# Two modulation parts move from beside the fourth mixer to beside the third

## The chip, the cores and the metric

The kernel runs on one core of one Trainium2 chip. The metric is the device time of one execution in microseconds (us); lower is better. Shown are the median of three runs and one execution that the hardware profiler recorded.

## The reference, cut to what matters

One inference step of a two-layer decoder trunk over 520 tokens (512 of a prompt, 8 of a sample group with a state of their own). In each layer, `mod` gives six vectors of 1024 per token group, which scale and shift the two norms and gate the two residual adds; four token mixers work on one input projection, each branch is projected and gated, and the sum goes through an output projection; a SwiGLU feed-forward block follows.

```python
def _block(x, c, st, pos, lb, p):
    mod = jax.nn.silu(c) @ p['ada_w'] + p['ada_b']
    sh1, sc1, g1, sh2, sc2, g2 = jnp.split(mod[:, None, :], 6, axis=-1)
    h = _rmsnorm(x, p['norm_mix_w']) * (1.0 + sc1) + sh1
    mix, new_st = _mixer(h, st, pos, lb, p)
    x = x + g1 * mix
    h = _rmsnorm(x, p['norm_ffn_w']) * (1.0 + sc2) + sh2
    gu = h @ p['w_gate_up']
    x = x + g2 * ((jax.nn.silu(gu[..., :D_FF]) * gu[..., D_FF:]) @ p['w_down'])
    return x, new_st
...
    # in _mixer, for the branches of the four mixers
    gates = jax.nn.sigmoid(proj[..., OFF_GATE:])
    for n, y_b in enumerate((y_rw, y_ret, y_gdn, y_hg)):
        term = gates[..., n * D_MODEL:(n + 1) * D_MODEL] * (y_b @ p['w_branch'][n])
        merged = term if merged is None else merged + term
```

## The kernel before, in words

All engines run hand-written programs that walk the same plan, a list made by `plan_layer` once for a layer. The four mixers stand in it in the order HG (HGRN2), RW (RWKV-7), GD (gated DeltaNet), RT (retention), each cut into stages: 19, 28, 26 and 11. `GIVEN[n][i]` says how many of the large tasks listed beside mixer n follow its stage i in the plan. Large tasks are

- `proj`: one of the eight 128-column tiles of a mixer's input projection, a product with 520 tokens in 48 matmuls (`large`, L828: eight blocks of the inner dimension, three products of rounded halves, two halves of the tokens);
- `gate`: such a product for a tile of a branch's gate, and four matmuls (eight records) of the branch output Y with `w_branch` (L862): two products;
- `ada`: half of one modulation part. Two weight tiles, four matmuls with 32 output columns each (L878). ScalarE copies the result (`take_modulation`, L1435);
- `turn`: eight small matmuls that gather two such halves (L894); VectorE transposes the result and adds the bias into `MOD` (`modulation`, L2424, L2428).

A part is two `ada` and one `turn`. Beside HG stand the projections of RW; beside RW those of GD and the gates of HG; beside GD the gates of RW and the projections of RT; beside RT the gates of GD. The gates of RT follow at the end. `with_modulation` puts the parts of mixer n before and between the last 2 x `PARTS_BESIDE[n]` of its tasks, as ada, task, ada, task, turn.

On TensorE a mixer stage issues small matmuls behind waits for operands (`operands`). Before each wait `fill` issues up to `FILL_AT[n][i]` steps of the large tasks in order, a step being a matmul of `large` or of a branch product (an ada has eight steps, a turn two). A task may begin only if it brings TensorE at most two products ahead of those that the plan has reached (`may_start`), a gate of branch n only when mixer n is through. What the plan then demands and is not done, `finish` issues to its end, with no waits of the mixer between. Products alternate between two PSUM banks; `bank` waits until the product before the last has been evacuated from its bank: a projection, an ada and a gate's first product by ScalarE (L1715, L1435, L1725), a gate's branch product and a turn by VectorE (L2481, L2424), each at its place in its own program, which follows the order of the plan.

Weights come as tiles of 512 KB into a ring of four (SP's queue, L705), in the order of use, but for a tile that follows an ada, which is loaded ahead of that ada's two tiles. A load waits until the last user of its slot is through. Every tile but those of an ada is split into a rounded half and a rest: the first by ScalarE (L1461, `round_weights`, at a place in the plan two tiles ahead) or POOL (L749), the second by POOL (L753).

The stages that matter here: GD's 12 and 18 broadcast rows and 13 and 19 compute scores (L1294, L1039), 14 and 15, 20 and 21 invert blocks (`inverse`: L1082, L1086, L1096, L1100), 16, 17, 22 and 23 are the chunks 0 to 3 (`chunk`: L1127, L1137, L1149, then the outputs L1161 and L1163, and the samples' sums L1111), 24 and 25 the branch's RMS norm (`rms_out`: sums L1015, ScalarE L1507 and L1509, VectorE L2097 to L2109, which writes Y). RT's 0 and 1 are rotations (L1015), 2 transposes to tokens (L1026, copied by VectorE at L1927), 3 and 6 scores (L1039), 4, 5, 7 and 8 the chunks 0 to 3, 9 and 10 its RMS norm, with Y written at L2106. After the last chunk of a mixer ScalarE sets a mark (L1471), for which VectorE's squares (L2097) wait, and stores the states.

Of the kernel before, what the change touches and what calls it, by code (L numbers as in the profile page):

```python
# [54 lines left out]
HG, RW, GD, RT = range(4)  # L55
# [5 lines left out]
def columns(*named):  # L61

    at, out = 0, {}
    for name, n in named:
# [27 lines left out]
AT_TILE = {("proj", 2, 2): 8, ("proj", 3, 6): 5, ("gate", 2, 0): 5, ("gate", 1, 7): 5}  # L92
AT_BANK = {("ada", 0, 18): 18, ("proj", 1, 2): 18, ("proj", 2, 0): 12}

PARTS_BESIDE = {HG: 4, RW: 2, GD: 0, RT: 2}

DIAGONAL = 5
GIVEN = {HG: [1, 1, 4, 1, 1, 0, 2, 0, 3, 0, 0, 2, 0, 1, 1, 0, 1, 2, 0],
         RW: [1, 1, 1, 2, 2, 1, 1, 1, 1, 1, 1, 1, 1, 0, 1, 0, 1, 0, 1, 1, 0, 0, 2, 0, 0, 1, 1, 0],
         GD: [1, 1, 0, 1, 0, 1, 1, 1, 1, 1, 0, 1, 0, 0, 1, 0, 1, 1, 0, 0, 0, 1, 1, 1, 1, 0],  # L100
         RT: [1, 3, 1, 4, 1, 0, 0, 1, 1, 2, 0]}
FILL_AT = {HG: [22, 22, 30, 46, 30, 30, 30, 38, 30, 30, 14, 30, 30, 0, 8, 8, 8, 30, 26],
           RW: [30, 30, 26, 18, 14, 30, 14, 22, 30, 38, 46, 26, 30, 48, 46, 24, 12, 32, 8, 30, 22, 12, 12, 4, 8, 30, 22, 30],
           GD: [38, 8, 10, 30, 46, 38, 30, 30, 34, 30, 34, 30, 42, 34, 8, 12, 0, 8, 14, 30, 16, 4, 8, 16, 30, 6],
# [6 lines left out]
def plan_layer():  # L111


    def gates(n):
        return [("gate", n, m) for m in range(KT)]

    def project(n):
        return [("proj", n, m) for m in range(8)] + ([("beta", n, 0)] if n == GD else [])

    def with_modulation(n, tasks):  # L120


        m = N_ADA_FIRST + ADA_STEP * sum(PARTS_BESIDE[x] for x in range(n))
        first = len(tasks) - 2 * PARTS_BESIDE[n]
        out = tasks[:first]
# [4 lines left out]

    assert N_ADA_FIRST + sum(PARTS_BESIDE.values()) * ADA_STEP == N_ADA
    beside = {HG: project(RW), RW: project(GD) + gates(HG), GD: gates(RW) + project(RT), RT: gates(GD)}
# [2572 lines left out]
```

## Time and profile before

| | before |
|---|---|
| median of 3 runs | 2399.49 us (2397.66 to 2406.66) |
| profiled execution | 2394.43 us, span from first to last instruction 2392.7 us |
| mean granted TensorE clock | 0.973 |
| TensorE busy, matmuls (PE) | 2268.9 us, 95% |
| TensorE busy, weight loads (PEld, beside PE) | 2106.5 us, 88% |
| VectorE (DVE) | 1041.6 us, 44% |
| POOL | 987.5 us, 41% |
| ScalarE (ACT) | 691.6 us, 29% |
| read from HBM | 219 MB, 96 GB/s with what is written |

Matmuls overlap, so busy times of TensorE's groups add up to more than the time they take; what a matmul costs is read from the start of one to the start of the next. Layer 0 takes the first half of the span, layer 1 the second.

### The profile page before, as it was taken

The page shows a single profiled execution, that of the slowest core. Times are in us where ns is not written, and L with a number is a line of the kernel's source. Part 1 is how long each engine was busy: PE and PEld are TensorE (multiplying, and loading weights), DVE is VectorE, ACT ScalarE, POOL GpSimd, SP SyncE. Part 2 cuts the span into 40 slices and gives each one's busy share as a digit, 9 for nine tenths or more (in the row PEclk, how much of TensorE's full clock was granted, in tenths as well). Part 3 has the DMA queues.
Part 4 walks back from the last instruction along what each step waited for, and adds up shares of the span by engine and source line. Part 5 has one row for each costly group of instructions (what it writes and reads, how often), then busy time and mean ns, then how long its engine had stood idle before and what let it go on. Part 6 is the DMA issues. An engine that isn't in the chain of part 4 may idle for free. (4 is left out here: it accounts for less than half of the span.)

```text
span 2392.7 us, 47012 instructions
## 1 busy us (share of the span) xinstructions
PE 2268.9 (95%) x20560; PEld 2106.5 (88%) x20560; DVE 1041.6 (44%) x1520; ACT 691.6 (29%) x885; POOL 987.5 (41%) x1166
## 2 busy tenths in 40 slices
PE   6989988999999999999989899799899999999997
PEld 3978977988889999999978699679888899999997
DVE  4174766674553512111133756766564444121112
ACT  3435221311323322222234352232121333222221
POOL 1532421352544545554544243124434554555553
PEclk8999989899999999999999999999999999999999
DMA  7332121111333243322233322211123232222222
GB/s 282 126 132 81 63 99 64 45 63 45 129 116 112 70 139 130 106 95 89 89 137 134 119 78 79 71 66 63 45 99 115 99 116 70 93 93 89 89 93 77
DMA packets 68460, 233.41 MB, mean 98 GB/s; under 512 B 10784, under 2 KB 11296, under 8 KB 67872
## 3 DMA queue, kind: packets, MB, share of 16 engines
q1 hardware_dynamic: 61344, 214.88, 25.9%
q10 hardware_dynamic: 6912, 15.53, 1.8%
q8 instruction: 162, 2.65, 0.4%
q14 instruction: 42, 0.34, 0.0%
HBM read 219.03 MB, written 11.35 MB: 96 GB/s over the span
## 5 line engine op out<-in xcount | busy, mean ns | idle before, releaser
L753 POOL TENSOR_TENSOR ring_lo<-ring,w_hi 128x256 fp32r<-128x256 f32 x1104 | 887.4, 834 | 1111.7 <-ACT w_hi L1461 1055.9
L828 PE MATMUL gm<-H_hi,ring_lo 128*128 128x260 f32 x3328 | 697.0, 291 | 11.0 <-POOL ring_lo L753 4.4
L828 PE MATMUL gm<-H_lo,w_hi 128*128 128x260 f32 x3328 | 685.7, 287 | 0.0
L828 PE MATMUL gm<-H_hi,w_hi 128*128 128x260 f32 x3328 | 681.8, 286 | 1.3 <-issue 1.3
L828 PEld LDWEIGHTS gm<-H_hi,ring_lo 128*128 128x128 f32 x3328 | 522.5, 191 | 46.0 <-issue 13.7
L828 PEld LDWEIGHTS gm<-H_lo,w_hi 128*128 128x128 f32 x3328 | 519.8, 190 | 6.9 <-issue 5.1
L828 PEld LDWEIGHTS gm<-H_hi,w_hi 128*128 128x128 f32 x3328 | 518.9, 190 | 7.0 <-issue 5.9
L1461 ACT ACTIVATE w_hi<-ring 128x1024 fp32r<-128x1024 f32 x256 | 270.3, 1056 | 454.1 <-PE gm L828 174.7
L1373 PE MATMUL gm<-AF_hi,ring_lo 128*128 128x260 f32 x704 | 142.1, 283 | 2.2 <-DVE AF_lo L2504 2.2
L2509 DVE TENSOR_TENSOR AT<-gm,GT 128x520 f32<-128x520 f32 x44 | 30.8, 700 | 255.3 <-ACT GT L1768 255.3
L1373 PE MATMUL gm<-AF_hi,w_hi 128*128 128x260 f32 x704 | 141.5, 282 | 0.0
L1373 PE MATMUL gm<-AF_lo,w_hi 128*128 128x260 f32 x704 | 141.3, 282 | 0.0
L2439 DVE TENSOR_SCALAR Y<-gm,MOD 128x520 f32<-128x520 f32 x32 | 24.3, 759 | 267.3 <-PE gm L1373 220.2
L775 POOL TENSOR_TENSOR X<-X,GT 128x520 f32<-128x520 f32 x32 | 54.6, 1706 | 201.4 <-DVE GT L2481 201.4
L1725 ACT ACTIVATE GT<-gm 128x520 f32<-128x520 f32 x64 | 38.7, 604 | 313.9 <-PE gm L828 309.6
L862 PE MATMUL gm<-Y,WB 128*128 128x260 f32 x512 | 123.3, 383 | 1.1 <-DVE Y L2106 1.1
L1373 PEld LDWEIGHTS gm<-AF_hi,ring_lo 128*128 128x128 f32 x704 | 108.3, 188 | 2.6 <-DVE AF_lo L2504 2.6
L1373 PEld LDWEIGHTS gm<-AF_lo,w_hi 128*128 128x128 f32 x704 | 108.6, 188 | 0.0
L1373 PEld LDWEIGHTS gm<-AF_hi,w_hi 128*128 128x128 f32 x704 | 108.3, 188 | 0.0
L2481 DVE SCALAR_TENSOR_TENSOR GT<-GT,gm 128x520 f32<-128x520 f32 x48 | 33.4, 697 | 166.3 <-PE gm L862 141.8
L862 PEld LDWEIGHTS gm<-Y,WB 128*128 128x128 f32 x512 | 92.2, 189 | 12.8 <-DVE Y L2106 1.5
L2513 DVE TENSOR_TENSOR AT<-gm,AT 128x520 f32<-128x520 f32 x44 | 30.8, 700 | 121.3 <-PE gm L828 118.3
(399 smaller groups left out, 2810.8 us busy)
## 6 DMA issues: line engine op xcount, KB each, us to landing
ring<-wall SPq DMA_DIRECT2D x372, 512.0 KB, 3.3
WB<-wbranch SPq DMA_DIRECT2D x32, 256.0 KB, 3.8
xsave<-X SPq DMA_DIRECT2D x2, 2080.0 KB, 12.8
X<-xsave ACTq DMA_DIRECT2D x8, 520.0 KB, 5.4
arena<-states ACTq DMA_DIRECT2D x8, 512.0 KB, 4.4
sst<-arena ACTq DMA_DIRECT2D x8, 512.0 KB, 2.7
X<-xt SPq DMA_DIRECT2D x1, 2080.0 KB, 12.1
y<-H SPq DMA_DIRECT2D x4, 520.0 KB, 2.7
```

The source lines that it names most:

```text
L753: ins = pool.tensor_tensor(ring_lo[:, SLOT[i], k], ring[:, SLOT[i], k], hi[:, k].bitcast(F32), ALU.subtract)
L775: pool.tensor_tensor(MG[:, m, :], MG[:, m, :], GT[:, :], ALU.add).then_inc(gate_used, 1)
L828: ins = pe.matmul(out[:, hf, 0:HALF], w[a][:, k, :], src[b][:, k, HALF * hf:HALF * (hf + 1)], start=first and a == "lo", stop=last and a == b)
L862: ins = pe.matmul(out[:, hf, 0:HALF], WB[:, m // 2 % 2, m % 2, k, :], Y[:, k, HALF * hf:HALF * (hf + 1)], start=k == 0, stop=k == 1)
L1373: ins = pe.matmul(out[:, hf, 0:HALF], w[a][:, i % 8, :], AF_parts[b][:, f, HALF * hf:HALF * (hf + 1)], start=f == 0 and a == "lo", stop=f ...
L1461: act.activation(w_hi[:, j % 2], ring[:, SLOT[splits[j][0]]], ACT.Copy).then_inc(hi_made, 1)
L1725: act.activation(h2(GT[:, :]), src, ACT.Tanh, scale=0.5).then_inc(done, 1)
L2439: step(ts(h2(WR), src, MOD[:, at + m, 0:1], None, MUL))
L2481: taken(stt(h2(GT[:, :]), h2(GT[:, :]), 1.0, src, ADD, MUL), done)
L2509: taken(tt(h2(AT[:, f % 2, :]), src, h2(GT[:, :]), MUL), done)
L2513: taken(tt(h2(AT[:, f % 2, :]), src, h2(AT[:, f % 2, :]), MUL), done)
```

## The change

Two of the eight modulation parts of a layer are computed beside GD instead of RT. The plan's counts follow: the last four projection tasks of GD's list get four ada and two turns between them, and the entries of `GIVEN` for the stages 21 to 24 of GD and 2, 3, 4, 8 and 9 of RT change with them. The ada results of GD's parts are kept in another buffer (`AD[GD]`, the place of GD's v, in place of `AD[RT]`), which the kernel has already. `FILL_AT` and everything else stay.

```diff
-PARTS_BESIDE = {HG: 4, RW: 2, GD: 0, RT: 2}
+PARTS_BESIDE = {HG: 4, RW: 2, GD: 2, RT: 0}
...
-         GD: [1, 1, 0, 1, 0, 1, 1, 1, 1, 1, 0, 1, 0, 0, 1, 0, 1, 1, 0, 0, 0, 1, 1, 1, 1, 0],
-         RT: [1, 3, 1, 4, 1, 0, 0, 1, 1, 2, 0]}
+         GD: [1, 1, 0, 1, 0, 1, 1, 1, 1, 1, 0, 1, 0, 0, 1, 0, 1, 1, 0, 0, 0, 2, 3, 2, 3, 0],
+         RT: [1, 3, 0, 2, 0, 0, 0, 1, 0, 1, 0]}
```

## Rows read from the trace of the kernel before

**Rows 1.** Stretches: length, then busy us (instructions) by engine, PEclk, DMA share, GB/s.

```profile
566.00:606.00 40.00, 38.56 (x379) 33.30 (x380) 25.98 (x36) 9.54 (x14) 12.50 (x13) 1.00 0.20 72
640.00:706.00 66.00, 64.03 (x481) 51.24 (x481) 37.32 (x42) 19.61 (x26) 28.24 (x27) 1.00 0.39 134
1739.00:1779.00 40.00, 38.05 (x378) 32.80 (x378) 26.37 (x36) 9.54 (x14) 12.53 (x13) 1.00 0.20 69
```

**Rows 2.** TensorE's groups by line: count, busy us, mean ns, idle before.

```profile
L878 PE MATMUL gm<-ring,CS 128*32 128x512 f32 x320 | 44.2, 625 | 2.0 <-DVE X L2478 2.0
...
L894 PE MATMUL gm<-arena,PICK 128*32 128x128 f32 x192 | 7.7, 279 | 1.9 <-ACT arena L1435 1.2 <-ACT GT L1725 0.7
```

**Rows 3.** VectorE's timeline, a turn in RT: start us, duration us, instruction.

```profile
698.05 0.32 DVE L2424 STREAM_TRANSPOSE MT<-gm 128x128 f32<-128x128 f32 x1
698.40 1.04 DVE L2428 TENSOR_TENSOR MOD<-MT,PR 128x36 f32<-128x36 f32 x1
```

**Rows 4.** TensorE's timeline, GD's second inverse; in brackets the idle time before.

```profile
570.71 0.69 PE L1082 MATMUL mx<-arena 32*32 32x32 f32 x32 [0.52 <-DVE arena L2369]
...
573.43 0.21 PE L1086 MATMUL mx<-arena 32*32 32x32 f32 x1
...
575.55 1.14 PE L1096 MATMUL mx<-arena 64*64 64x64 f32 x16 [0.74 <-DVE arena L1999]
```

**Rows 5.** ScalarE's timeline, the same stretch.

```profile
571.45 0.79 ACT L1495 ACTIVATE arena<-mx 32x256 f32<-32x256 f32 x2 [6.71 <-PE mx L1082]
576.79 0.59 ACT L1500 ACTIVATE arena<-mx 64x512 f32<-64x512 f32 x1 [4.56 <-PE mx L1096]
```

**Rows 6.** Timelines of ScalarE, VectorE and TensorE: a load wait; GD's RMS sums.

```profile
643.63 1.06 ACT L1461 ACTIVATE w_hi<-ring 128x1024 fp32r<-128x1024 f32 x1 [2.65 <-DMA ring<-wall]
...
601.23 0.18 ACT L1471 ACTIVATE mark<-CN 4x1 f32<-4x1 f32 x1
...
604.02 1.41 DVE L2097 TENSOR_TENSOR arena<-arena 128x1040 f32<-128x1040 f32 x1
...
605.48 2.02 PE L1015 MATMUL mx<-arena,CN 128*128 128x260 f32 x8
```

**Rows 7.** Timelines of TensorE and VectorE: gates' branch products; RT's copies to tokens.

```profile
615.99 1.91 PE L862 MATMUL gm<-Y,WB 128*128 128x260 f32 x8
617.55 0.59 PE L828 MATMUL gm<-H_hi,ring_lo 128*128 128x260 f32 x2
...
640.17 1.91 PE L862 MATMUL gm<-Y,WB 128*128 128x260 f32 x8
642.02 1.06 PE L878 MATMUL gm<-ring,CS 128*32 128x512 f32 x8
...
646.06 2.47 DVE L1927 COPY arena<-mx 128x1024 f32<-128x1024 f32 x2
```

**Rows 8.** Timelines of TensorE and ScalarE, the end of RT.

```profile
691.11 1.92 PE L1015 MATMUL mx<-arena,CN 128*128 128x260 f32 x8
...
697.27 0.64 PE L894 MATMUL gm<-arena,PICK 128*32 128x128 f32 x16 [0.35 <-ACT GT L1725]
...
704.63 2.02 PE L862 MATMUL gm<-Y,WB 128*128 128x260 f32 x8 [0.56 <-DVE Y L2106]
...
696.62 0.60 ACT L1725 ACTIVATE GT<-gm 128x520 f32<-128x520 f32 x1
```

**Rows 9.** Stretches of 2 us with a lower granted clock, and one without matmuls.

```profile
542.00:544.00 2.00, 1.42 (x8) 1.41 (x7) 0.42 (x1) 0.00 (x0) 0.00 (x0) 0.50 0.00 0
...
174.00:176.00 2.00, 0.00 (x0) 0.00 (x0) 0.74 (x1) 1.13 (x2) 1.75 (x3) 1.00 0.10 35
...
178.00:180.00 2.00, 2.00 (x9) 1.31 (x9) 1.86 (x5) 0.16 (x1) 0.00 (x0) 0.50 0.00 0
```

**Rows 10.** TensorE's timeline, the same matmuls in GD's chunks 0 and 1.

```profile
542.60 1.97 PE L1137 MATMUL mx<-arena 128*128 128x64 f32 x8 [0.58 <-DVE arena L2031]
...
553.10 1.00 PE L1137 MATMUL mx<-arena 128*128 128x64 f32 x8
```

## Prediction

> **What bounds the kernel now.** I read the busy times of the two stretches that the change touches, then TensorE's timeline in them, then what ScalarE and VectorE do beside it. The stretches are the second half of the third mixer (GD) with the four projections of RT beside it, and the fourth mixer (RT) with the gates of GD beside it. In both TensorE is busy nearly throughout: 38.6 of 40 us and 64.0 of 66 us in layer 0, 38.1 of 40 us in the GD stretch of layer 1 [rows 1]; at 2.4 GHz (granted 1.00) in all three. So the time there is TensorE's work plus the moments in which it waits for a mixer's next operand. The layers repeat each other, so I price one and double it. There is little to win by moving work: GD has 1.4 us without TensorE work and RT 2.0.
>
> **What is moved.** Two parts per layer, each of two "ada" products and one "turn". The 40 ada products have 44.2 us, 1.1 us each; 192 records of turns are 12 turns with 7.7 us, 0.64 each [rows 2]. Two parts are 4 x 1.1 + 2 x 0.64 = 5.7 us of TensorE per layer, out of RT and into GD: zero, if no wait changes. Their other instructions move with them. ScalarE copies each ada result out of PSUM (four short copies); VectorE turns and adds (0.32 + 1.04 us, twice [rows 3]). The eight loads of 512 KB move on SP's queue; the DMA engines are 0.20 busy in GD and 0.39 in RT [rows 1], so bandwidth is no limit, but the ring of four is: each ada pair holds two slots. POOL's splits of the RT projections keep their order, and its w_hi still has two halves; I count nothing for it, because GD leaves POOL at 12.5 of 40 us [rows 1]. The new waits of VectorE are those for the turns, after chunk 2 and after the RMS sums of GD; behind them stand the samples' steps and the branch's output. TensorE makes the turn last before it goes on, so it has nothing ready that VectorE could have served meanwhile: nothing for the first; the second delays Y, but the first gate of GD has 48 matmuls in front of Y, which cover it (uncovered it would be 1.36 us). What is left is the waits, and these depend on what TensorE has to fill them.
>
> **GD, the second block inverse (stages 20 and 21).** At each wait for a mixer operand the program first emits up to FILL_AT steps of the large tasks, but may begin a task only if that leaves it at most two products ahead of what is due. Counted through with that rule, the four waits of the inverse have 15, 16, 4 and 4 matmuls before; after, ada 40 and projection 4 are the two products, and the fill is 12, 0, 0, 0. One fill matmul is 0.13 us (16 between the end of L1082 at 571.4 and L1086 at 573.43 [rows 4]). So: the first wait grows by 3 x 0.12 = 0.4 us. In the second, ScalarE's copy ends at 572.2 [rows 5]; L1086 can start 1.1 us sooner than now, but 0.9 us are then bare. The third has 0.74 us bare now [rows 4] and gets the 0.5 us of its lost fill and some tenths more, as the two small products overlap nothing: 0.7 more. The fourth waits for L1500, which ends at 577.4 [rows 5], 0.7 us after L1096's end at 576.7. Together 2.7 us. Bounds: 1.4 (only what the lost 4 + 4 matmuls and the first wait cost) and 39 - 12 = 27 matmuls, 3.4 us.
>
> **GD, the RMS sums.** Now projection 6 ends early in chunk 3; afterwards it ends with chunk 3's last fill, because the ada products and the finishing of projection 5 stand before it. The first gate tile of GD takes its ring slot, so that load is issued only then, and ScalarE's rounding of that tile, which stands in its queue ahead of the store of the states, has to wait for it. This kernel shows such a wait in RT: ScalarE waits 2.65 us for the tile that the products freed whose copy it has just made [rows 6]; with that copy and the issue some 3.4 us from release to landing. Rounding is 1.06 us, then comes the mark (0.18), then VectorE's squares (1.41), which release the sums; today mark, squares and sums follow each other without a pause, 601.23 to 605.48 [rows 6]. 3.4 + 1.06 + 0.18 + 1.41 + semaphores 0.15 = 6.2 us, against 8 ada steps and 21 matmuls, 3.6 us: 2.6 us bare. Bounds: 0 (the tile lands as early as now) and 3.4.
>
> **RT.** Without ada 40 the fill before the two token transposes is gate 4, all 52 steps of it, split over both; the second transpose comes some 6 us later, and the first scores find nothing left to cover VectorE's copy, of which two take 2.47 us [rows 7]: 1.23 + 0.15 = 1.4 us bare. In chunk 3 the seventh gate has 24 + 24 + 4 steps and is finished before the RMS sums, where now 22 steps lie behind them. Behind the sums then lies only the first gate of RT. Its bank is freed by ScalarE's tanh of gate 7, which stands behind two passes over the sums and a table load: the sums end at 693.03, the tanh at 697.22, and the turn that it releases starts at 697.27 [rows 8], so 4.2 us bare in place of 0.35 us before the turn: + 3.9. Off go the 0.56 us that the branch waits for Y [rows 8], because VectorE has no turn (1.36 us) ahead of Y; some 0.5 us that chunk 3 now waits bare, by my estimate, for ScalarE's copy; and three times 0.3 us by which an ada or a turn starts later behind a gate's branch products than a large matmul does (1.85 us from their start, against 1.56 [rows 7]). RT: 1.4 + 3.9 - 0.56 - 0.5 - 0.9 = + 3.3 us. Bounds: 0 and 5.7.
>
> Per layer 2.7 + 2.6 + 3.3 = 8.6 us, at most 12.5, at least 1.4, before the clock.
>
> **The clock.** In the first chunk of GD, which has no fill, the granted clock is 0.50 from 542 on [rows 9], and TensorE had nothing before it but small matmuls with pauses between; the 8 matmuls of L1137 take 1.97 us there and 1.00 us in the next chunk [rows 10]. After 2 us with no matmul at all, 174 to 176, it falls to 0.50 too (1.2 GHz) [rows 9]. The inverse left without large matmuls looks like the first, the 4.2 us pause in RT like the second. Such a chunk pays 1.0 us for L1137 alone; it has four groups of that size, and the fill behind it pays until the clock is back: 2.6 to 4.1 by my estimate from that row. I take 3.0 for GD if it falls; in RT up to 6 us at half rate lie in the 48 matmuls of the next gate, so 2.5. Both together 5.5 per layer; neither is sure, and I take 3.0. The Trainium skill, "TensorE: Matmul & The Clock Gate", section "HAM oscillation — how this bites in real kernels", has every such pause start the next tile at half clock, at half of the throttled time: by it both falls would be counted, 11 us for two layers and not 6, and the sum would be 2425 us. The trace agrees on the factor two (1.97 against 1.00), not on every pause.
>
> **Sum.** 2 x (8.6 + 3.0) = 23.2 us on the profiled execution's 2394.4 us (span 2392.7 us, 1.7 us around it): 2417.6. The median of the runs shown, 2399.5, is 5 us above that execution; I add half of it and forecast 2420 us.
>
> **The rivals.** (1) The clock holds at 2.4 GHz: 2394.4 + 17.2 + 2.5 = 2414 us, and 2409 if the gate tile lands early as well. For it: in the inverse of today pauses of 0.52 and 0.74 us change nothing [rows 4]. The same page of the Trainium skill says under "What's actually happening" that such ramps cost under 1% and should not be fitted: that is this rival. The trace shows 0.50 for many microseconds after less, so 0.2. (2) It balances: RT gives back the whole 5.7 us and GD takes no more than that, since VectorE and ScalarE chains in RT shorten by the turns they lose (2 x 1.36 us) and their copies: 2394 to 2405 us, 0.17. (3) Faster: the ada products fall into GD's pauses. It decides if chunk 3 and the RMS sums get no new wait, that is, if the gate tile's load is released before chunk 3 ends: then at most 1.4 us of the 5.7 are hidden and RT gains 5.7 + 0.9: 2 x (4.3 - 6.6) = -5 us, 2390; for over 0.5% RT's load waits of ScalarE (2.65 us [rows 6]) must have been on the path as well. 0.06. (4) It does not do what it says: the ring cannot hold two ada tiles beside the projections without TensorE waiting for a split. One load wait of 3.4 us per part is 2 x 2 x 3.4 = 14 us more: 2434 us. Against it: each ada pair's two slots are released a whole projection before the next pair needs them. 0.10. The forecast has 0.47.
>
> **Chances and range.** A measurement of this kernel can tell about 0.5%, 12 us, from no change. Slower by more: the forecast, (4) and just over half of (1): 0.69. Faster by more: 0.06. Within: 0.25. The range leaves out (3) and the lower half of (2): 2402 to 2434 us.
>
> **What would show it.** Right: in GD's second inverse no L828 rows between L1082 and L1100, and bare time 2 to 3 us; a load wait of ScalarE at the rounding before L1471 and TensorE waiting for L2097's result before L1015; in RT a pause of over 4 us behind L1015 ended by L1725; granted clock 0.50 in one or both places. Wrong: RT shortened by 5 us or more, or GD's stretch longer by less than 7 us.

## The result and the profile after

| | before | after |
|---|---|---|
| median | 2401.03 us (2397.66 to 2406.66) | 2433.68 us (2424.31 to 2438.19) |
| ratio, 95% interval | | 1.0139 (1.0105 to 1.0172) |
| profiled execution, span | 2392.7 us | 2434.0 us |
| mean granted TensorE clock | 0.973 | 0.962 |

The changed kernel is slower, as forecast, but by 32.7 us between the medians and 41.3 us between the spans, where 20.5 us was forecast over the median. The waits came nearly all as described; the term for the clock was far too small, and one term was missing.

To read this, one stretch serves as a ruler: from GD's second broadcast rows (the start of L1294 in its second half) to the sums of the feed-forward norm (the first L1007 after RT). It holds all that the change touches. In the profile of before it takes 250.58 us in layer 0 and 250.57 us in layer 1; after, 268.90 and 270.71: 18.3 and 20.1 us more, 38.5 of the 41.3.

First TensorE in GD of layer 0, by its timeline (start us, duration us, instruction, in brackets the idle time ahead of it and what ended it):

```profile
572.00 0.69 PE L1082 MATMUL mx<-arena 32*32 32x32 f32 x32 [0.90 <-DVE arena L2369]
573.57 0.21 PE L1086 MATMUL mx<-arena 32*32 32x32 f32 x1 [0.88 <-ACT arena L1495]
...
575.70 1.96 PE L1096 MATMUL mx<-arena 64*64 64x64 f32 x16 [1.43 <-DVE arena L1999]
578.41 1.96 PE L1100 MATMUL mx<-arena 64*64 64x64 f32 x16 [0.74 <-ACT arena L1500]
580.30 1.93 PE L878 MATMUL gm<-ring,CS 128*32 128x512 f32 x8
582.16 1.97 PE L1127 MATMUL mx<-S,arena 128*128 128x64 f32 x8
...
618.85 3.53 PE L1015 MATMUL mx<-arena,CN 128*128 128x260 f32 x8 [2.75 <-DVE arena L2097]
```

No large matmul stands between the inverse's steps any more; all four waits are bare (TensorE has no matmul in them), 3.95 us together, against 0.52 and 0.74 in [rows 4]. From the third on the same work takes nearly twice as long: L1096 1.96 us against 1.14 [rows 4], and the RMS sums 3.53 us against 2.02 [rows 6]. The granted clock of the stretches (length, then busy us by engine, PEclk, DMA share, GB/s) says why:

```profile
570.00:574.00 4.00, 2.22 (x81) 1.90 (x82) 3.55 (x9) 0.75 (x2) 0.00 (x0) 1.00 0.44 139
574.00:578.00 4.00, 2.24 (x43) 1.94 (x32) 2.48 (x4) 0.24 (x1) 0.00 (x0) 0.52 0.40 127
578.00:582.00 4.00, 3.59 (x24) 1.98 (x24) 1.49 (x2) 2.39 (x4) 1.41 (x2) 0.50 0.00 0
582.00:586.00 4.00, 4.00 (x16) 2.81 (x13) 2.07 (x3) 0.00 (x0) 2.37 (x3) 0.50 0.70 228
586.00:590.00 4.00, 4.00 (x24) 3.52 (x24) 1.30 (x3) 0.00 (x0) 0.00 (x0) 0.77 0.10 38
...
614.00:618.00 4.00, 2.10 (x18) 1.89 (x16) 1.00 (x1) 2.23 (x3) 1.02 (x2) 1.00 0.93 302
618.00:622.00 4.00, 3.15 (x8) 2.53 (x9) 0.80 (x1) 2.56 (x3) 2.75 (x3) 0.57 0.72 270
...
718.00:722.00 4.00, 4.00 (x24) 4.00 (x24) 3.93 (x3) 0.00 (x0) 4.00 (x3) 0.63 0.00 0
```

Where the kernel before had 1.00 throughout [rows 1], the clock is at 0.50 (1.2 GHz) in three places: from the inverse into chunk 2, behind the wait for the RMS sums, and behind RT's pause. SyncE's, ScalarE's and VectorE's timelines show the wait ahead of the sums:

```profile
612.43 1.32 SPq L705 DMA_DIRECT2D ring<-wall  x2
...
612.44 0.60 ACT L1715 ACTIVATE PJ<-gm 128x520 f32<-128x520 f32 x1 [1.77 <-PE gm L828]
615.75 1.06 ACT L1461 ACTIVATE w_hi<-ring 128x1024 fp32r<-128x1024 f32 x1 [2.71 <-DMA ring<-wall]
616.71 0.19 ACT L1471 ACTIVATE mark<-CN 4x1 f32<-4x1 f32 x1
...
617.00 1.79 DVE L2097 TENSOR_TENSOR arena<-arena 128x1040 f32<-128x1040 f32 x1 [3.08 <-ACT mark L1471]
```

Projection 6 ends, SyncE issues the load of GD's first gate tile, ScalarE waits 2.71 us for it, and mark, squares and sums come behind. In [rows 6] mark, squares and sums follow without a pause.

In RT, VectorE, TensorE and ScalarE:

```profile
661.99 1.23 DVE L2397 TENSOR_TENSOR arena<-PJ,arena 128x1024 f32<-128x1024 f32 x1
...
665.49 2.17 PE L790 MATMUL gm<-CN 128*128 128x128 f32 x18
667.50 1.04 PE L1026 MATMUL mx<-CN,PJ 128*128 128x128 f32 x8
...
673.75 1.16 PE L1039 MATMUL mx<-PJ 64*128 64x128 f32 x16 [1.39 <-DVE arena L1927]
...
710.68 1.92 PE L1015 MATMUL mx<-arena,CN 128*128 128x260 f32 x8
716.84 0.51 PE L828 MATMUL gm<-H_hi,ring_lo 128*128 128x260 f32 x2 [4.24 <-ACT GT L1725]
...
716.18 0.60 ACT L1725 ACTIVATE GT<-gm 128x520 f32<-128x520 f32 x1
```

The scores wait 1.39 us for VectorE's copy, and after the sums TensorE stands for 4.24 us until ScalarE's tanh of gate 7, where [rows 8] has 0.35. New, and in no step of the prediction: 18 records of L790, nine small matmuls of no use which the program issues ahead of the token transposes to keep TensorE busy. It issues them only while a product is open. Before, an ada product had just been closed there, and none appeared; now gate 4 is open. Both transposes had their operands by then (L2397, the later one, ended at 663.2); the nine hold them up by 2.0 us.

### The profile page after: what moved, and what is told of

It is laid out like the page before. It is cut to its first block and busy times, and to the rows that moved or that the text cites. A ratio compares the mean times of both kernels' runs of the same rounds, so it can differ in the third digit from the quotient of the medians.

```text
span 2434.0 us, 47084 instructions
## 1 busy us (share of the span) xinstructions
PE 2289.0 (94%) x20596; PEld 2126.9 (87%) x20596; DVE 1037.7 (43%) x1520; ACT 692.1 (28%) x885; POOL 991.4 (41%) x1166
## 5 line engine op out<-in xcount | busy, mean ns | idle before, releaser
L828 PE MATMUL gm<-H_hi,ring_lo 128*128 128x260 f32 x3328 | 704.5, 293 | 18.4 <-ACT GT L1725 9.0
L1715 ACT ACTIVATE PJ<-gm 128x520 f32<-128x520 f32 x64 | 38.7, 605 | 158.1 <-PE gm L828 146.1
## 6 DMA issues: line engine op xcount, KB each, us to landing
X<-xt SPq DMA_DIRECT2D x1, 2080.0 KB, 12.2
```

The lines of the kernel that those rows point to most:

```text
L828: ins = pe.matmul(out[:, hf, 0:HALF], w[a][:, k, :], src[b][:, k, HALF * hf:HALF * (hf + 1)], start=first and a == "lo", stop=last and a == b)
L1715: act.activation(h2(PJ[:, n % 2, m, :]), src, ACT.Copy).then_inc(done, 1)
```

## The experiments

Executions of one kernel differ by up to 27 us, more than most of the effects below, so each experiment is read in the ruler stretch too. A ruler length comes from one profiled execution with its two layers; in e2, e3 and e4 this was the fastest execution of its kernel. In the table: its length in layer 0 and 1, what the mean of the two is above before (250.6), and the ratio of the whole time to before with its 95% interval.

| kernel | layer 0, 1 (us) | above before | ratio |
|---|---|---|---|
| after | 268.90, 270.71 | +19.2 | 1.0139 (1.0105 to 1.0172) |
| e1_small_work | 264.61, 264.23 | +13.8 | 1.0102 (1.0071 to 1.0132) |
| e2_bare_inverse | 256.91, 256.23 | +6.0 | 1.0062 (1.0033 to 1.0091) |
| e3_pool_rounds | 265.37, 264.35 | +14.3 | 1.0103 (1.0058 to 1.0149) |
| e4_due_earlier | 261.09, 260.81 | +10.4 | 1.0107 (1.0057 to 1.0158) |
| e5_rt_fill | 265.76, 266.10 | +15.4 | 1.0126 (1.0085 to 1.0168) |
| e6_no_token_small | 268.04, 268.85 | +17.9 | 1.0121 (1.0080 to 1.0163) |
| e7_one_part | 255.47, 255.49 | +4.9 | 1.0047 (1.0023 to 1.0072) |
| e8_all | 254.31, 253.91 | +3.5 | 1.0024 (1.0000 to 1.0047) |
| e9_before_small_work | 250.59, 250.56 | 0.0 | 0.9986 (0.9962 to 1.0009) |
| e10_all_more | 253.17, 252.53 | +2.3 | 1.0006 (0.9984 to 1.0028) |

The ratios of one group of runs share their runs of before; these had medians of 2397.34 us (e1 to e4), 2400.56 (e5 to e8) and 2400.40 (e9, e10).

**e1_small_work: is the clock a price of its own?**

```diff
 # operands(..., free=0), after fill and keep_busy:
+    if free:
+        keep_busy(free, gm[:, half_only.index(True), 1, HALF:HALF + P128])
 # inverse(cp), one entry for each of its four waits:
+    free = (3, 4, 6, 3) if at_stage[0] == GD and cp else (0, 0, 0, 0)
 # rms_out(n)
-    operands()
+    operands(busy=12 if n == GD else 0)
```

> After the change, with small matmuls of no use (0.21 us each) put into TensorE's bare waits of GD: 3, 4, 6 and 3 into the four waits of the second inverse, 12 into the wait for the RMS sums. Nothing else moves, and the waits themselves stay. Theory (the clock is a price of its own, beside the bare time): the granted clock stays 1.00 there, the 5.3 us per layer that the matmuls behind the inverse lose at 0.50 and the 1.6 us of the RMS sums come back, 2 x 6.9 = 14 us: 2420 us. Rival (the bare time is the whole price, or the clock falls because of the shape of the inverse's matmuls): no gain, 2434 us or a little more.

TensorE's timeline (L1100 and L1104 are here what L1096 and L1100 are in before; the last row is the turn behind the RMS sums), and one stretch with its clock:

```profile
574.75 1.14 PE L1100 MATMUL mx<-arena 64*64 64x64 f32 x16
...
576.69 1.14 PE L1104 MATMUL mx<-arena 64*64 64x64 f32 x16
...
619.25 0.65 PE L896 MATMUL gm<-PJ,PICK 128*32 128x128 f32 x16 [1.19 <-ACT PJ L1439]
```

```profile
574.00:578.00 4.00, 4.00 (x50) 3.54 (x52) 1.92 (x4) 1.98 (x4) 0.00 (x0) 1.00 0.14 50
```

The waits are as long as they were and the clock is 1.00: the same matmuls take 1.14 us again. From L1082 to chunk 3 the stretch falls from 29.8 and 29.0 us to 24.9 in both layers, so there the clock alone had cost 4 to 5 us. The whole gain is 5.4 us per layer, not 6.9: at full clock TensorE reaches the turn sooner and waits 1.0 to 1.2 us for ScalarE's copy of the last ada, which stands behind Ln and Exp of the sums. The theory holds in the stage, and the rivals fall: the bare time is not the whole price, and the same matmuls run at full clock.

RT's pause was not filled in this way, since no PSUM bank is free there: the sums hold the four of mx, gate 7's two products the four of gm. It wasn't tried.

**e2_bare_inverse: does it need the moved parts at all?**

```diff
 # kernel before; inverse(cp), the fill at its four waits
+    most = (12, 0, 0, 0) if at_stage[0] == GD and cp else (None,) * 4
 # operands(..., most=None)
-    fill(FILL_AT[at_stage[0]][at_stage[1]])
+    fill(FILL_AT[at_stage[0]][at_stage[1]] if most is None else most)
```

> The kernel before, its modulation parts where they were; only the fill of GD's second inverse is cut from 15, 16, 4 and 4 matmuls to the 12, 0, 0 and 0 that the changed kernel has there. Theory (what costs is that the look-ahead of two products is used up, not the moved work itself): 2.7 us bare and some 5 us of lower clock per layer, 15 us: 2416 us; with the clock held, 2406 us. Rival (the ada products, their loads or copies cost by being in GD): no change, 2401 us.

TensorE's timeline (L1084, L1098, L1102 are L1082, L1096, L1100 of before), and a stretch behind it:

```profile
563.25 0.69 PE L1084 MATMUL mx<-arena 32*32 32x32 f32 x32 [1.00 <-DVE arena L2371]
...
566.96 1.75 PE L1098 MATMUL mx<-arena 64*64 64x64 f32 x16 [1.43 <-DVE arena L2001]
569.45 1.97 PE L1102 MATMUL mx<-arena 64*64 64x64 f32 x16 [0.74 <-ACT arena L1502]
```

```profile
570.00:574.00 4.00, 4.00 (x27) 3.88 (x25) 2.08 (x2) 0.97 (x2) 2.86 (x3) 0.50 0.00 0
```

With no ada in GD, the empty look-ahead alone gives the waits of the changed kernel (1.43, 0.74) and its clock: 6.0 us per layer against 7.5 expected, 14.4 us in the medians. Its bare time is 2.8 us above before (5.2 against 2.4 from L1294 to RT), so 3 us are the clock's, as much as the prediction took as the full price of GD's inverse. The loss here does not come from the products that were moved in, but from what they displace.

**e3_pool_rounds: the wait ahead of the RMS sums**

```diff
-BUSY = {..., (GD, 12), (GD, 22), (RT, 0), (RT, 6)}
+BUSY = {..., (GD, 12), (GD, 22), (GD, 23), (RT, 0), (RT, 6)}
```

> After the change, but POOL and not ScalarE rounds the first gate tile of GD, so that the mark for VectorE's squares does not stand behind the wait for that tile. Theory: the 2.75 us bare before the RMS sums go, and the 1.6 us that the sums lose at the lower clock with them: 2 x 4.3 = 9 us, 2425 us. Rival (the squares come late for another reason, the samples' sums or the turn): no change, 2434 us. Rival (POOL, 1.9 us for the rounding in place of 1.06, makes the gate wait): 2434 us or more, with a wait of TensorE at the first gate.

Timelines of POOL, VectorE and TensorE:

```profile
608.99 1.89 POOL L749 TENSOR_TENSOR w_hi<-ring,CN 128x1024 fp32r<-128x1024 f32 x1 [9.64 <-DMA ring<-wall]
...
607.12 1.24 DVE L2097 TENSOR_TENSOR arena<-arena 128x1040 f32<-128x1040 f32 x1
...
609.11 1.92 PE L1015 MATMUL mx<-arena,CN 128*128 128x260 f32 x8
...
614.86 0.64 PE L894 MATMUL gm<-PJ,PICK 128*32 128x128 f32 x16 [0.60 <-ACT PJ L1435]
```

POOL gets the late tile at 608.99, after the squares have begun: the sums wait for nothing, and the clock behind them is 1.00. 4.9 us per layer come back (4.3 expected), though the turn now waits 0.6 to 1.0 us. The rivals fall.

**e4_due_earlier: the parts in GD, another due order**

```diff
-    GD: [..., 1, 1, 0, 0, 0, 2, 3, 2, 3, 0],
+    GD: [..., 1, 1, 0, 2, 0, 3, 1, 1, 3, 0],
```

> After the change, with the parts still beside GD, but the plan's counts of the stages 19 to 24 changed from 0, 0, 2, 3, 2, 3 to 2, 0, 3, 1, 1, 3: the first ada and projection 4 are due before the inverse, so the look-ahead holds ada and projection 5 there (15, 16, 4 and 4 matmuls), and projection 6 ends in the middle of chunk 3. Theory: the inverse is full again (2.7 + 5.3 us) and the gate tile lands early (2.6 + 1.6 us): 2 x 12.2 = 24 us, 2409 us. If only the inverse mends: 2418 us. Rival (the moved products cost by themselves): 2434 us.

Timelines of TensorE and ScalarE:

```profile
570.65 1.07 PE L878 MATMUL gm<-ring,CS 128*32 128x512 f32 x8 [2.09 <-ACT PJ L1435]
...
615.12 0.64 PE L894 MATMUL gm<-PJ,PICK 128*32 128x128 f32 x16 [0.81 <-ACT PJ L1435]
...
570.00 0.60 ACT L1435 ACTIVATE PJ<-gm 128x512 f32<-128x512 f32 x1 [6.90 <-DVE mark L2371]
```

The clock stays at 1.00 in GD, the inverse is filled, the sums wait 0.57 us. Of the expected 12.2 us per layer, 8.8 come: the second ada wants the bank of the first, and ScalarE copies the first only where its program has it, after its step for the scores, so TensorE waits 2.09 us; the turn waits 0.81. The medians show only 3.4 us of the 17.7 for both layers. The profiled execution is the fastest of four (2414.55 us at a mean clock of 0.972; the others took 2428.75 to 2432.99 at 0.962 to 0.966), so whether the clock held in GD in the other three is not shown.

**e5_rt_fill and e6_no_token_small: the two places in RT**

```diff
 # e5
-    RT: [38, 26, 38, 26, 0, 8, 30, 8, 24, 30, 30]}
+    RT: [38, 26, 38, 26, 0, 8, 30, 8, 8, 14, 30]}
 # e6, retention(), ahead of the token transposes
-    operands(busy=9)
+    operands()
```

> After the change, with FILL_AT of RT's chunk 3 lowered from 24 to 8 and of its RMS sums from 30 to 14, so that 22 steps of the seventh gate stay behind the sums. Theory (the 4.24 us pause is gate 7 being used up too early): the pause shrinks to under 1 us, the stage from the sums to the next gate's branch product loses 3.5 us and the 1.5 us at the lower clock: 2 x 5 = 10 us, 2424 us. Rival (the chain of ScalarE behind the sums sets the end whatever is put in it, or the fill taken from chunk 3 leaves it bare): the time moves ahead of the sums, 2434 us.

> After the change, without the nine small matmuls of no use ahead of RT's token transposes. In the kernel before they were not issued, since no product was open there; in the changed kernel gate 4 is. Theory: TensorE had its operand, so each layer gets 2.0 us back, 4 us in all: 2430 us. Rival (they hold the clock through the 1.39 us wait ahead of the scores): the granted clock falls behind that wait, and nothing is won.

TensorE in e5, the RMS sums of RT and the first matmul behind the last branch product of GD's gates:

```profile
699.05 2.02 PE L1015 MATMUL mx<-arena,CN 128*128 128x260 f32 x8 [1.05 <-DVE arena L2097]
...
705.32 0.51 PE L828 MATMUL gm<-H_hi,ring_lo 128*128 128x260 f32 x2 [0.34 <-ACT GT L1725]
```

The pause goes from 4.24 to 0.34 us and the clock behind it stays at 1.00; 1.05 us come back as a wait ahead of the sums, where fill was taken away. Against the changed kernel the ruler gains 3.1 and 4.6 us, 3.9 against 5 expected.

In e6 the stretch from the second rotation to the transposes is 25.63 us against 27.64 in both layers: the 2.0 us, exactly. The 1.39 us behind stays, and the clock stays at 1.00 through it, so these small matmuls bought nothing there. In the ruler only 0.9 and 1.9 us show, because the clock took more elsewhere in this execution: behind RT's pause in layer 0, in GD in layer 1.

**e7_one_part: half the change**

```diff
-PARTS_BESIDE = {HG: 4, RW: 2, GD: 2, RT: 0}
+PARTS_BESIDE = {HG: 4, RW: 2, GD: 1, RT: 1}
...
-    GD: [..., 0, 0, 0, 2, 3, 2, 3, 0],
-    RT: [1, 3, 0, 2, 0, 0, 0, 1, 0, 1, 0]}
+    GD: [..., 0, 0, 0, 1, 1, 2, 3, 0],
+    RT: [1, 3, 0, 2, 1, 0, 0, 1, 1, 2, 0]}
```

> Half the change: one part beside GD (between the last two projections), one left beside RT (with the last two gates). The inverse then has the fill of the kernel before, and so has the end of RT; the transposes of RT have that of the changed kernel. Theory (the price hangs on where the look-ahead is used up): GD within 1.5 us of before, RT 3.4 us per layer longer: 2 x 4 = 8 us, 2409 us. Rival (each moved part costs the same): half of the difference, 2417 us.

It is 4.9 us per layer above before in the ruler, a quarter of the loss for half of the work; by the ratios (1.0047 and 1.0139) it is a third. Beyond the moved work GD is 2.3 us longer than before, where 1.5 at most was expected, and RT 2.6, where 3.4 was. GD's inverse stands to 0.02 us as in before, RT's end too; most of what is left is 1.39 + 2.0 us at the transposes and 0.5 us ahead of GD's sums. So the price goes mainly by place, not by part.

**e8_all, e10_all_more and e9_before_small_work: mends together, and the lesson of e1 on the kernel before**

```diff
 # e8: e5 and e6 together, and
-    GD: [..., 1, 1, 0, 0, 0, 2, 3, 2, 3, 0],
+    GD: [..., 1, 1, 1, 1, 0, 3, 1, 1, 3, 0],
 # e10: e8, and RT's third FILL_AT entry 38 -> 18, and the lines of e9
 # e9 on the kernel before: chunk(), at its three waits
+    small = (4, 3, 3) if n == GD and c == 0 else (0, 0, 0)
-    operands()
+    operands(busy=small[0])   # small[1], small[2] at the other two
```

> All mends together, both parts beside GD: counts of GD's stages 18 to 24 as 1, 1, 0, 3, 1, 1, 3 (as in the run with earlier dues, but the first ada is due one stage earlier, so that ScalarE has copied it before the second wants the bank, 2.09 us there), RT's fill of 8 and 14, and no small matmuls ahead of the transposes. Theory: of the 10.4 us per layer that the run with earlier dues was above before between GD's second scores and the end of the layer's mixers, 2.1 + 5 + 2.0 go: 2 x 1.3 us above before, 2400 us beside 2397. Rival (the parts cost in GD by themselves): 10 us or more above before.

> The kernel before, with 4, 3 and 3 small matmuls of no use in the three bare waits of GD's chunk 0, where it has no fill and its granted clock was 0.50 for 8 us. Nothing of the change is in it. Theory (a bare stretch pays twice, once by waiting and once by the clock, and small work in it saves the second payment): the granted clock stays 1.00, the stretch from chunk 0 to the second broadcast rows falls from 17.8 and 18.7 us to about 14.5 us, 2 x 3.5 = 7 us less than before: 2394 us beside 2401. Rival (the small matmuls delay the chunk by as much as the clock gives back): no change, 2401 us.

> The run with all mends together, and two things more: RT's fill ahead of the token transposes is 18 in place of 38, so that 16 of gate 4's steps are left for the wait ahead of the scores (1.39 us bare), and GD's chunk 0 has the small matmuls of the run on the kernel before. Theory: 1.4 us less per layer between GD's second scores and the end of the mixers (3.5 us above before becomes 2.1), and 3.5 us less in chunk 0: 2 x (2.1 - 3.5) = 3 us faster than before, 5 us slower than before with those small matmuls. Rival (the parts cost in GD whatever hides them): 7 us above before and more.

In e8 the clock is 1.00 in the whole stretch; what is bare there is 7.5 to 7.8 us against 3.9 before. Beside the 1.39 us ahead of RT's scores, which e8 leaves, the largest new wait is

```profile
575.91 0.51 PE L828 MATMUL gm<-H_hi,ring_lo 128*128 128x260 f32 x2 [1.07 <-ACT PJ L1715]
```

with 0.8 us at the turn and 1.0 at RT's sums. So 3.5 us per layer stay, more than the 1.3 expected. The ruler gives 7.1 us for both layers, but the medians (2410.12 and 2400.56 us) differ by 9.6, close to the rival's 10, so e8 alone does not decide against it. e10 brings the 3.5 to 2.3 (2.1 expected), 4.5 us for both layers, where its rival has 7 or more.

In e9, chunk 0 of GD (here L1138 is L1137), a row of TensorE's timeline and the two stretches around it:

```profile
537.36 1.10 PE L1138 MATMUL mx<-arena 128*128 128x64 f32 x8
```

```profile
536.00:540.00 4.00, 4.00 (x35) 3.66 (x34) 1.40 (x4) 0.00 (x0) 0.00 (x0) 1.00 0.00 0
540.00:544.00 4.00, 4.00 (x37) 3.65 (x34) 1.14 (x3) 1.93 (x3) 0.43 (x1) 1.00 0.00 0
```

1.10 us where [rows 10] has 1.97, at 1.00 where [rows 9] has 0.50. From chunk 0 to the second broadcast rows it takes 14.61 us in both layers, against 18.69 and 17.76 before: 7.2 us less, as expected, and the ruler behind it stays the same. The median is 4 us lower, 2396.21, but with an interval of 0.9962 to 1.0009 this can't be told from no change; nor can e10's 2400.36 us, where 3 us less than before were expected. No version here is clearly faster than the kernel before.

## Why the prediction was right and wrong

Per layer, the prediction's terms against the changed kernel's timelines. The moved 5.7 us are taken out of both mixers; the lines named clock are what is left of a mixer's difference when its bare time is taken off, so they hold small rests too.

| term, us per layer | forecast | layer 0 | layer 1 |
|---|---|---|---|
| GD, bare: inverse and RMS sums | 2.7 + 2.6 | 5.6 | 6.4 |
| GD, clock | } 3.0 with RT | 6.6 | 6.8 |
| RT, bare: 1.4 + 3.9 - 0.56 - 0.5 | 4.2 | 4.25 | 4.25 |
| RT, small matmuls ahead of the transposes | none | 2.0 | 2.0 |
| RT, clock, less the earlier start (-0.9) | } | -0.1 | 0.7 |
| sum | 11.6 (2.7 + 2.6 + 3.3 + 3.0) | 18.3 | 20.1 |

- GD, the inverse: right in each of its four waits. Forecast were 0.4, 0.9, 0.7 and 0.7 us more; measured 0.38, 0.88, 0.69 and 0.74. The rule of two products ahead gave the fill as it came: 12, 0, 0 and 0.
- GD, the RMS sums: right, by the wait and its cause (2.75 us and, in layer 1, where the tile came 3.66 us after ScalarE was free, 3.70, above the bound of 3.4). e3 takes it away by its cause.
- RT: right in its four waits (1.39; 4.24 in place of 0.35; neither the wait for Y nor the 0.47 us in chunk 3). Wrong by 2.0 us: "the first scores find nothing left to cover VectorE's copy" looked at the fill behind the transposes and not at what is issued ahead of them when a product is open. The row could not be in the trace of before; the condition is a line of the program.
- The clock is the step that failed: "neither is sure, and I take 3.0", with 3.0 for GD's inverse and 2.5 for RT as full prices. The runs show 7.4 and 8.4 us per layer (the two clock lines, with the 0.9 of the earlier start put back). First, in these profiles the falls were no matter of chance: the clock fell in the inverse in all ten layers profiled with it bare (after, e2, e3, e5, e6), behind RT's pause in all ten that had it, behind the RMS sums in all six that waited 2.7 us or more there, and in no layer where the place was filled. So 5.5 and not 3.0 belonged into the sum. Second, the price in the inverse was 4 to 5 us and not 3.0 (it was 3 in e2, with no ada there), since it was counted from chunk 2 on, while the inverse's own second half (L1096, 1.96 us in place of 1.14) and the ada behind it (1.93 in place of 1.06 [rows 7]) run at the lower clock as well. Third, the RMS sums had no price at all, though the forecast's own pause of 2.6 us there was no shorter than the one in [rows 9] behind which the clock fell (2.42 us in TensorE's timeline): 1.5 us in layer 0, where the sums took 3.53 us. RT's 2.5 was too much: e5, which takes the pause away, shortens RT by 3.9 and 4.6 us, of which 2.9 is bare time, so the clock cost 1.0 and 1.8 us there.
- The last step lost some more: the sum was 23.2 us, but only half of the 5 us between the profiled execution and the median was added, so the forecast lies 20.5 us over the median.
- The Trainium skill, "TensorE: Matmul & The Clock Gate", section "HAM oscillation — how this bites in real kernels", has waits for loads behind each of which the next tile starts at half clock; applied to both falls it would have given 2425 us. The trace agrees behind RT's pause (4.24 us, then 0.50). The bare inverse is not such a case, since it has small matmuls between waits of 0.7 to 1.4 us, and the clock fell there too. It did not fall behind every wait: 1.39 us ahead of RT's scores left it at 1.00. The same page of the Trainium skill says under "What's actually happening" that the ramp costs under 1% of a typical kernel's span and should not be fitted to a count. The size agrees: 15.8 us in two layers are under 0.7% of 2434. But it was 40% of this loss, so a forecast of a change of this size can't leave it out.
- The rivals: (1) fell: in the profile after, the clock held at none of the three places in either layer. (2) and (3) fell: RT is not shorter but 0.45 and 1.2 us longer, having lost 5.7 us of work. (4) would have given the measured time, 2434 us, but not by its mechanism: no wait of TensorE in the stretch is ended by POOL or a load. ScalarE and POOL wait for other tiles as well (3.3 us at 562.9 and 17 us at 601.4, in layer 0), but the only late tile that reaches TensorE is the one in the forecast.
- The moved work itself nearly cancels: e2 has a third of the loss without it, e8 leaves 3.5 of 19.2 us with both parts in GD, and e7 pays a quarter to a third for half.

## What to carry to other kernels

When small products take places in a look-ahead that is counted in products, price the stage that they leave without work, not the products. Here a stage left without large matmuls, and a pause of 2.7 us or more, was paid twice, once by waiting and once by the clock behind it; single waits of up to 1.4 us in the ruler were paid once. Price the first kind in full, the matmuls that end it included. And read what a program issues only under a condition (an open bank, a free half): a change of order can switch it on.

## What the runs showed of the hardware

Unexpected was how much identical code varies outside the change. RW's chunks in layer 1 have the same instructions in the kernel before and in e7; the first two lines are of before, the last two of e7:

```profile
1530.00:1534.00 4.00, 2.83 (x24) 2.43 (x25) 2.83 (x6) 0.00 (x0) 0.00 (x0) 1.00 0.88 284
1538.00:1542.00 4.00, 3.23 (x28) 2.68 (x28) 3.30 (x7) 0.00 (x0) 0.00 (x0) 1.00 0.00 0
```

```profile
1530.00:1534.00 4.00, 2.88 (x13) 2.50 (x12) 1.60 (x3) 0.00 (x0) 0.00 (x0) 0.50 0.50 191
1538.00:1542.00 4.00, 4.00 (x23) 3.67 (x23) 0.00 (x0) 0.39 (x1) 0.00 (x0) 0.50 0.00 0
```

Both executions had small matmuls with short waits (0.59 us) between; in one the clock was at 1.00, in the other at 0.50. Over the ten profiles of the first three groups of runs (before, after, e1 to e8) the time ahead of the ruler in layer 0 is 551 to 563 us and that between the two rulers 922 to 935 us, while the ruler of one kernel repeats between the layers to within 2 us, and where no clock falls to 0.02 us (before and e7) or 0.4 us (e8). So runs of one kernel spread by up to 27 us, and effects below 0.5% have to be read from stages, with the caution that a stage is read from one execution. What decides in which execution the clock falls in RW's chunks, these runs do not show.
